# One-core hybrid SSM/attention layer: the second load of x in four pieces from stage O on, and three instead of six matmuls of ones between stages M and U

### Which function is being tuned?

```python
def reference(x, ...):                      # x: (1, 256, 2048) float32
    h = rmsnorm(x, norm_mix_pre)
    proj = h @ w_in
    ...                                     # y_ssm, y_attn and the two gates
    merged = g_ssm * y_ssm + g_attn * y_attn
    x = x + rmsnorm(merged @ w_mix_out, norm_mix_post)      # needs x a second time
    h = rmsnorm(x, norm_ffn_pre)
    x = x + rmsnorm(conv_ffn(h, w_up, conv_w, conv_b, w_down), norm_ffn_post)
    return x
```

### What does the change do?

GpSimd issues x in four pieces of 64 rows (512 KB each), the first when O's last 16 halves begin, the others 6 halves apart (M-16, M-10, M-4, M+2); the gain row follows after six halves of M. The wait for the x load counts four pieces. Three matmuls of `ones` instead of six stand ahead of the transposes.

```diff
-            pool.wait_ge(half_used, HALF["M"])
-            for s in range(2):
-                pool.dma_start(x_again[:, s, :], x_view[:, s, :]).then_inc(x_again_in, 16)
+            for n in range(4):
+                s, rows = n // 2, slice(64 * (n % 2), 64 * (n % 2) + 64)
+                pool.wait_ge(half_used, HALF["M"] - 16 + 6 * n)
+                pool.dma_start(x_again[rows, s, :], x_view[rows, s, :]).then_inc(x_again_in, 16)
+            pool.wait_ge(half_used, HALF["M"] + 6)
             pool.dma_start(mix_gain[:], norm_mix_post.rearrange("a d -> (a d)").partition_broadcast(P)).then_inc(gain_in[0], 16)
...
-            pool.wait_ge(x_again_in, 32)
+            pool.wait_ge(x_again_in, 64)
...
-            dve.wait_ge(x_again_in, 32)
+            dve.wait_ge(x_again_in, 64)
...
-            for n in range(6):
+            for n in range(3):
                 mm(bank[7][:], ones[:], x_again[:, 0, 0:WIDE])
```

### Where does the old version spend its time?

The page is one execution under the profiler, slowest core; times in us unless marked ns, Lnnn a source line. Parts: engine busy times, 40 slices in busy tenths (PEclk is TensorE's granted clock), DMA queues, the critical chain, the costliest instruction groups (busy, mean ns, idle before and its releaser), DMA issues.

```text
span 1831.6 us, 34379 instructions
## 1 busy us (share of the span) xinstructions
PE 1805.5 (99%) x9519; PEld 1527.4 (83%) x9519; DVE 1306.4 (71%) x2436; ACT 1098.5 (60%) x2147; POOL 162.0 (9%) x230
## 2 busy tenths in 40 slices
PE   8999999999999999999999999999999999999997
PEld 7888888888888888888888888877888888888886
DVE  6766687897888788777755555555787787775554
ACT  6554566666666667666755455544766666665443
POOL 2000001110110110111100000001111111110000
PEclk9999999999999999999999999999999999999999
DMA  7656666665666665666666666666566666666664
GB/s 214 205 165 184 179 184 177 199 185 176 198 184 187 179 199 161 191 200 201 198 200 189 185 195 192 215 217 188 156 190 187 188 185 186 187 185 190 194 195 147
DMA packets 362388, 345.00 MB, mean 188 GB/s; under 512 B 29073, under 2 KB 291361, under 8 KB 361569
## 3 DMA queue, kind: packets, MB, share of 16 engines
q1 hardware_dynamic: 357024, 325.14, 59.8%
q0 software_dynamic: 5280, 19.23, 3.2%
q10 hardware_dynamic: 32, 0.01, 0.0%
HBM read 342.13 MB, written 2.16 MB: 188 GB/s over the span
## 4 chain that ended last, share of the span: by engine, by line
PE 91%; DVE 3%; issue 2%; ACT 2%; DMA 1%; DVEq 0%; ACTq 0%; SPq 0%
PE bank L1467 37%; PE bank L1454 33%; PE bank L1456 17%; PE bank L1474 3%; ACT w_hi L516 1%; DMA raw<-in_w_mix_out 1%; DVE cc L1080 1%; DVE w_lo L892 1%; PE bank L1591 0%; DVE xc L1091 0%; DMA x_rows<-in_x 0%; DVE upad L898 0%; DVE out_t L1442 0%; ACT cc L626 0%; DVE cs_rows L1122 0%
## 5 line engine op out<-in xcount | busy, mean ns | idle before, releaser
L892 DVE TENSOR_TENSOR w_lo<-raw,w_hi 128x512 fp32r<-128x512 f32 x1224 | 856.0, 707 | 477.1 <-ACT w_hi L516 469.6
L516 ACT ACTIVATE w_hi<-raw 128x512 fp32r<-128x512 f32 x1224 | 761.7, 629 | 513.7 <-PE bank L1467 274.7
L1454 PE MATMUL bank<-h_s,w_hi 128*128 128x512 f32 x1824 | 658.1, 403 | 0.4 <-DVE h_s L910 0.3
L1456 PE MATMUL bank<-h_s,w_lo 128*128 128x256 f32 x1824 | 511.9, 281 | 0.0
L1454 PEld LDWEIGHTS bank<-h_s,w_hi 128*128 128x128 f32 x1824 | 342.6, 188 | 85.5 <-issue 5.3
L1454 PE MATMUL bank<-o_s,w_hi 128*128 128x512 f32 x1024 | 362.6, 399 | 2.5 <-issue 0.9
L1456 PEld LDWEIGHTS bank<-h_s,w_lo 128*128 128x128 f32 x1824 | 344.8, 189 | 0.4
L1467 PE MATMUL bank<-w_hi,y_s 128*128 128x512 f32 x1024 | 316.9, 389 | 0.0
L1456 PE MATMUL bank<-o_s,w_lo 128*128 128x256 f32 x1024 | 287.3, 281 | 0.0
L1467 PE MATMUL bank<-w_hi,h_s 128*128 128x512 f32 x768 | 241.9, 394 | 2.7 <-DVE w_lo L892 2.7
L1454 PEld LDWEIGHTS bank<-o_s,w_hi 128*128 128x128 f32 x1024 | 192.4, 188 | 50.9 <-DVE o_s L1329 1.3
(11 more groups left out here) (217 smaller groups left out, 1243.1 us busy)
## 6 DMA issues: line engine op xcount, KB each, us to landing
raw<-in_w_in SPq DMA_DIRECT2D x576, 256.0 KB, 3.0
raw<-in_w_up SPq DMA_DIRECT2D x256, 256.0 KB, 3.2
raw<-in_w_ssm_out SPq DMA_DIRECT2D x128, 256.0 KB, 3.3
raw<-in_w_down SPq DMA_DIRECT2D x128, 256.0 KB, 3.5
raw<-in_w_attn_out SPq DMA_DIRECT2D x64, 256.0 KB, 3.3
raw<-in_w_mix_out SPq DMA_DIRECT2D x64, 256.0 KB, 3.5
cs_rows<-cs_dram POOLq DMA_DIRECT2D x16, 512.0 KB, 5.0
cs_rows<-cs_dram POOLq DMA_DIRECT2D x16, 256.0 KB, 6.2
```

The source lines that it names most:

```text
L516: act.activation(w_hi[:, c % 4, :, :], raw[:, slot, 2 * m:2 * m + 2, :], ACT.Copy).then_inc(hi_done, 1)
L892: dve.tensor_tensor(w_lo[:, c % 4, :, :], raw[:, (c // 2) % 4, 2 * (c % 2):2 * (c % 2) + 2, :], w_hi[:, c % 4, :, :].bitcast(F32), ALU.sub ...
L1454: pe.matmul(bank[b][:], w_hi[:, w[0], w[1], w[2]], src[:, k0 + k, :], start=start and k == 0, stop=False, skip_group_check=True)
L1456: last = pe.matmul(bank[b][:, T:2 * T], w_lo[:, w[0], w[1], w[2]], src[:, k0 + k, 0:T], start=False, stop=True, skip_group_check=True)
```

### How fast was the old version?

| | before |
|---|---|
| median of 3 runs | 1833.48 us (1832.99 to 1833.67) |
| profiled execution, its own time | 1833.28 us |
| span in the profile | 1831.6 us |
| TensorE busy | 1805.5 us (99%) |
| VectorE / ScalarE / GpSimd busy | 1306.4 / 1098.5 / 162.0 us |
| mean granted TensorE clock | 0.997 of full |
| DMA | 345.00 MB, mean 188 GB/s |

### What was predicted before the run?

TensorE was taken to bound the kernel nearly everywhere. From 1833.5 us, 4.2 for the stall early in M and 1.5 between M and U gave 1827.8; predicted 1828.0 us, 8 times in 10 between 1826.3 and 1830.4.

### Faster or slower?

Run time stayed within half a per cent, down by 0.27%.

| | before | changed |
|---|---|---|
| median, measured side by side, 22 runs each | 1832.11 us (1825.62 to 1836.52) | 1827.76 us (1821.45 to 1829.22) |
| profiled execution, its own time | 1833.28 us | 1827.77 us |
| its span | 1831.6 us | 1826.1 us |

The ratio is 0.9973, with a 95% interval of 0.9964 to 0.9982: faster by 0.27%, about 5 us. The two profiled executions differ by 5.5 us of span.

What follows compares the result with a forecast made beforehand.

Steps and rivals of the forecast that it cites:

- The price of the stall: Early M, 1190 to 1200 us: 17 matmuls not started at 0.22 us, about 3.8 us, with the clock's recovery about 4.2.
- What takes the stall away: Early M: with 1.5 MB ahead and 1.5 MB left, weights come about 2 us late, under the 4 us prepared; stall vanishes.
- rate of the pieces: Ahead of M: 512 KB every 8.2 us add 62 GB/s to the 199 needed, which should be absorbed.
- That reserve: In M: weights are prepared three halves (4 us) ahead, more than the expected lateness of about 2 us.
- M to U: Between M and U: with half the ones, U's first half moves from 1279.6 to about 1278.1 us, 1.5 us gained.
- the first transpose: Between M and U: needs the first two of VectorE's four sums, about 1275.8 us, so starts some 1.9 us earlier.
- The feared clock drop between M and U: Between M and U: thinner work lets the clock fall, 2 us back, alone ending near 1829.8 us; chance of within 0.2% 0.17.
- The size of the whole gain: Whole kernel: 1833.5 - 4.2 - 1.5 = 1827.8 us; chance of faster by over 0.2% 0.80.

### Why the prediction came out, and which of its steps did not

The main cause of the measured gain (5.5 us between the profiled executions, ratio 0.9973) is that 3 MB of x and gain row no longer go to the transfers in one block beside the weight stream. Before, ScalarE had to wait 5.76 us for one half of the weights, TensorE idled 2.49 us and then ran at half clock for some microseconds; the stages O and M together took 368.25 us, and 363.92 without it. The second, smaller part is the shorter stretch between stages M and U, where three filler matmuls of `ones` stand instead of six: 1.50 us.

**The price of the stall (predicted 4.2 us): right, 4.33 measured.** It was counted in matmuls not started (28 instead of 45 in ten microseconds), not in idle time alone. The idle time (2.49) would have given little more than half; the rest is the slower clock after the gap (0.50 of full from 1198 to 1200 us, 0.81 in the next two). The Trainium skill, "TensorE: Matmul & The Clock Gate", Part 1, names two levels of this clock, 1.2 and 2.4 GHz; the trace agrees, with granted clocks of 0.50 and 1.00 in the stretches that lie wholly in one of them.

**What takes the stall away: right in outcome, too wide in its account.** The prediction gave it to halving the block: x half before M, 1.5 MB left, weights late by about 2 us. (Its rate of the pieces, 62 GB/s, should read 64: 524288 bytes every 8.2 us.) In the changed kernel's trace ScalarE did not wait for a load at all in O or M; with the same loads and six ones it waited once, 1.3 us. With the last 1.5 MB left in one block, its longest wait was 2.30 us, the size that the prediction gave. But the pieces and the earlier start were not needed: with the kernel before and only the gain row issued six halves of M later, O and M took 363.91 us and TensorE did not idle. And the early start by itself does nothing: the same 3 MB block issued 16 halves earlier stalled TensorE in O (2.07 us idle, 28 matmuls in ten microseconds, 1833.14 us). Two waits of 2.28 and 2.04 us, with ScalarE catching up between them, were hidden by the halves prepared ahead; one of 5.76 was not. That reserve was put at 4 us and is smaller: of waits of 5.76 and 5.43 us TensorE idled 2.49 and 2.07, so about 3.3 us were hidden each time.

Why the weights lose so much to the block is only argued. The transfers were full while ScalarE waited (399 GB/s from 1194 to 1196 us). The Trainium skill, "DMA: Bandwidth & Descriptors", section "Queues, rings and completion order", says that each DMA engine takes turns between its queues by whole packets. In the trace of the kernel before, between 1150 and 1230 us, 432 packets of GpSimd's queue moved 3.15 MB and 7852 of the queue with the weights 14.30 MB, about 7.3 against 1.8 KB each. If these are the packets of that rule, an estimate is that the block takes more than half of the transfers while both queues are full. No run here changed the packet size.

**M to U (predicted 1.5 us): right, 1.50 measured.** Changing nothing but the number of ones gave the same 5.50 us from M's end to U's first matmul. One step missed harmlessly: the first transpose was to start some 3.3 us after M's end, behind the first two of VectorE's four sums, and it started at 2.85 (1271.47 - 1268.62). The prediction had split the 2.68 us of the four sums evenly; in the trace the first three take 0.48 us each and the fourth 1.49. U's first matmul waits for the splits behind all four sums, so that earlier start brought nothing; its own predicted place, 5.6 us, came to 5.50.

**The feared clock drop between M and U: a real risk, priced somewhat high.** It was put at 2 us. It did not come in the changed kernel's profiled execution, but came in one of a kernel that differs only in an undelayed gain row, and cost 38.78 - 37.49 = 1.29 us. With no ones at all it came too, and cost 1.27 us.

**The size of the whole gain: part of the hit is luck.** The sum took 5.7 us off a start of 1833.5. The medians of 22 runs fell by 4.35 us, from 1832.11 to 1827.76, and the ratio says about 5. So the start and the gain were both forecast some 1.4 us too high, and the two errors cancel in the predicted time. The start was the median of three runs, and the stall was priced from one profiled execution (1833.28 us). The mean granted clock of the runs suggests that this was the dearer of two kinds. Of 42 runs of the kernel before, beside the experiments, that lie above 1830 us, 14 had a mean clock of 0.997 and a median of 1833.7 us, and 28 had 0.998 and a median of 1831.6. The two kernels with six ones and no stall had 0.998 in all 22 runs and 1829.1 to 1829.8 us in their upper group. So the stall costs about 4 us where the clock falls behind it, and seems to cost only 2 to 3 in the commoner case (1831.6 against 1829.5 us; with three ones 1830.7 against 1827.8); no execution of that case was profiled, so this is not shown.

### What carries over to other kernels?

Price a stall of TensorE by the matmuls missing in the stretch, idle and half clock together, not by its idle time. A side load beside a weight stream cost nothing here as long as each single delay was shorter than the work prepared ahead (about 3.3 us), so spread the side loads, and try first the cheapest edit that breaks the block (here one wait before the last load). Filler matmuls ahead of a known wait should end when that wait does: more is delay (1.27 to 1.73 us here), none cost the clock (1.27 us). Take the starting time from many runs before adding up a forecast of 0.3%.

### What did the hardware show beyond that?

No single gap of over 1.2 us preceded the clock's fall between M and U in the kernel with four pieces, three ones and an undelayed gain row (0.12 us after the ones, then 1.14 us between the transposes, by its timeline), and the same gaps left the clock at 1.00 in the changed kernel. Gap lengths alone thus did not decide it.

The runs of every kernel but the one without ones fall in two groups some 6 us apart, both with and without the stall (in the changed kernel 5 of 22 lie at 1821.5 to 1821.9). The one profiled execution of the lower group, of the kernel with the undelayed gain row, took 1636.31 - 1307.19 = 329.12 us from U's first GELU to the long run of matmuls in stage D, the changed kernel's 1641.25 - 1306.11 = 335.14, with the same code in U. The cause stays open.
